# Expert weights of a two-layer mixture-of-experts backbone: one 2 MB transfer a matrix in place of two of 1 MB, in a ring of 10 places in place of 20

## The chip, the core and the metric

The kernel runs on one core of a Trainium2 chip. Its time is the device time of one execution, in microseconds. Five engines have instruction streams of their own: TensorE (PE), VectorE (DVE), ScalarE (ACT), GpSimd (POOL) and SyncE (SP), which here only issues DMA transfers. 16 DMA engines serve all queues.

## What is computed

Two layers over 1024 latent and 256 context tokens of width 1024, all in float32. Each layer has a token mixer (layer 0: grouped attention beside an mLSTM; layer 1: differential attention beside latent attention) and then a mixture of 32 experts, of which a router gives each token two. Layer 0 sends 1280 tokens through the experts, layer 1 the 1024 latent ones. The part that the change touches is this one:

```python
def expert_block(args):
    xb, e = args
    return (jax.nn.silu(xb @ w1[e]) * (xb @ w3[e])) @ w2[e]
```

w1 and w3 are 1024 x 512, w2 is 512 x 1024: 2 MB each, 6 MB an expert, 192 MB a layer. Every weight is read once.

## The kernel before

After each mixer, `mix_out` adds the output projection, computes the router's scores tile by tile and stores the rows that go to the experts. Then `ffn` opens one block with three parts.

`route` counts the tokens of each expert on DVE and makes an order of the 32 experts (`R.perm`), a table of rounds (`R.table`) and a list of rows. The experts stand in an order that mixes many and few tokens; where this text says expert 6 or expert 23, it means the place in that order, from 0. A round is 32 rows of one expert, an expert has at least two rounds. Layer 0 has 98 rounds, layer 1 has 89. Expert 3 of layer 0 has four rounds, expert 23 two and expert 24 six.

`experts` runs the rounds. POOL gathers the rows of a round with an indirect DMA from DRAM, four rounds ahead, DVE turns them, PE multiplies: `up` forms x w1 and x w3 in one product (the two matrices stand beside each other, `R.pair`), ACT and DVE make the hidden rows, and `down` multiplies them with w2, one round later. So PE's order is up(round r + 1), down(round r), up(round r + 2) and so on. ACT copies the result and stores it to DRAM from one of four buffers.

The weights come through a ring in SBUF. A transfer (`load_chunk`) is half a matrix: 8 KB for each of 128 partitions, 1 MB. An expert has six, in the order w1, w3 (first halves), w1, w3 (second halves), w2, w2. The ring has `RING` = 20 places. SP issues them in order. Place q is used again by transfer q + 20, which waits until PE has read it: PE counts `w_used` up at six matmuls of a round, four in `up` and two in `down`, and with `last` for the last round of the expert that held the place, SP waits for

```python
sp.wait_ge(w_used, last * CHUNKS + (3, 3, 5, 5, 12, 13)[chunk])
```

Count 3 comes at the middle of the last round's `up`, 5 at the first matmul of the `down` behind it, 12 within the last round's own `down`, one round later, and 13 with the next `up`. PE waits in `up` for the first halves of w1 and w3 before the first half of the product, for the second halves before the second, and in `down` for each half of w2.

Before the order of the experts is known, the weights of the first two experts (`FIXED`) are loaded: in layer 1 `mix_out` issues the first eight transfers, one a tile (`EARLY_SLOTS`), into a part of the ring that is called `w_early`; the rest of the ring is `w_ring`. At the end of layer 1 the places of the last experts take the old x (`R.x_left`), and `combine` gathers the experts' rows into the first places and adds all up.

Of the kernel before, what the change touches and what calls it, by code (L numbers as in the profile page):

```python
# [29 lines left out]
P = 128  # L30
D = 1024
# [1278 lines left out]
def mix_out(nc, g, A, layer, M, R):  # L1310
# [18 lines left out]
    with nc.cleanup_on_exit():  # L1329
# [35 lines left out]
        with nc.Block() as block:  # L1365

            @block.sync
            def _(sp):
# [932 lines left out]
def odd_mix(g, A, L):  # L2301

    M = Shared()
    M.sections = [(NTL // 2, 0, 0)]
    M.w_out = A["o_w_out"][0]
    M.x_rows = lambda t: g.x_dram[t * P + CTX:(t + 1) * P + CTX, :]
    M.x_from = M.x_rows
    M.heads, M.rows = CH, L.cat[:, :, 0:CW]
    M.gain = L.gain["o_g_sub"].unsqueeze(1).to_broadcast([P, CH, CV])
    M.gate = None  # L2310
    M.room = L.room[:, :]
    M.turned = None
    M.halves = (lambda t: L.cat[:, t, 0:CW], lambda t: L.cat[:, t, CW:])
    M.early, M.late = min(FIXED * CHUNKS, EARLY_SLOTS), ()
    return M


def route(nc, g, A, layer, R, nt, early, block):
# [49 lines left out]

    @block.sync
    def _(sp):  # L2370
        for q in range(early, fixed * CHUNKS):
            load_chunk(sp, A, layer, R, q // CHUNKS, q // CHUNKS, q % CHUNKS)
        sp.wait_ge(R.tabled, 1)
        for u in range(fixed, RING // CHUNKS):
            e = expert_of(sp, R, u)
            for q in range(u * CHUNKS, (u + 1) * CHUNKS):
                load_chunk(sp, A, layer, R, e, u, q - u * CHUNKS)

    @block.tensor
    def _(pe):  # L2380
# [152 lines left out]
    return sp.value_load(R.perm[0:1, bass.ds(u, 1)], min_val=0, max_val=NE - 1)  # L2533


def load_chunk(sp, A, layer, R, e, u, c):

    slot = (u * CHUNKS + c) % RING
    name, part = (("w1", "w3")[c % 2], c // 2) if c < 4 else ("w2", c - 4)
    src = A[name][layer, bass.ds(e, 1), :, :].rearrange("o (p c k) n -> c p (o k n)", p=P, c=2)[part]  # L2540
    sp.dma_start(R.slots[slot].rearrange("p h n -> p (h n)"), src).then_inc(R.w_in[slot], 16)


def experts(nc, g, A, layer, M, R, block):
# [32 lines left out]
    def _(sp):  # L2577

        for u in range(3, NE):
            e = expert_of(sp, R, u)  # L2580
            for c in range(CHUNKS):
                q = u * CHUNKS + c
                if q < RING:
                    load_chunk(sp, A, layer, R, e, u, c)
                    continue
                of, chunk = (q - RING) // CHUNKS, (q - RING) % CHUNKS
                if chunk == 0 or (of, chunk) == (0, 0):
                    start, more = span_of(sp, of)
                    last = start + more
                sp.wait_ge(w_used, last * CHUNKS + (3, 3, 5, 5, 12, 13)[chunk])  # L2590
                load_chunk(sp, A, layer, R, e, u, c)

        if layer:

            start, more = span_of(sp, NE - 3)
            sp.wait_ge(w_used, (start + more) * CHUNKS + 3)
            for n in range(NTL):
                sp.dma_start(R.x_left(n), M.x_rows(n)).then_inc(R.x_in, 16)

# [39 lines left out]
    def _(pe):  # L2639
        pe.sem_inc(y_out, 1)  # L2640

        def take(u, c):
            q = u * CHUNKS + c
            pe.wait_ge(R.w_in[q % RING], (q // RING + 1) * 16)

        def up(u, gb):

            pe.wait_ge(x_turned, gb + 2)
            pe.wait_ge(h_ready, gb + 1)
            for c in range(0, 4, 2):  # L2650
                take(u, c)
                take(u, c + 1)
                at = (u * CHUNKS + c) % RING
                w = R.pair(at).rearrange("p a h n -> p a (h n)")
                for kk in range(4):
                    for n in range(QU):
                        rows, k = slice(n * UNIT, (n + 1) * UNIT), 2 * c + kk
                        mm = pe.matmul(ps_h[rows, :], xT[:, k * UNIT:(k + 1) * UNIT], w[:, :, kk * DE + n * P:kk * DE + (n + 1) * P], start=k == 0, stop=k == KD - 1)  # L2658
                        if kk % 2 == 0 and n == 0:
                            mm.then_inc(w_used, 1)  # L2660
            mm.then_inc(up_done, 1)

        def down(u, now):

            pe.wait_ge(y_out, now)
            pe.wait_ge(h_turned, now)
            for i in range(2):
                take(u, 4 + i)
                w = R.slots[(u * CHUNKS + 4 + i) % RING]
                for kk in range(2):  # L2670
                    k = 2 * i + kk
                    for n in range(QU):
                        mm = pe.matmul(ps_y[n * UNIT:(n + 1) * UNIT, :], hT[:, k * UNIT:(k + 1) * UNIT], w[:, kk, n * 256:(n + 1) * 256], start=k == 0, stop=k == 3)  # L2673
                        if kk == 0 and n == 0:
                            mm.then_inc(w_used, 1)
            mm.then_inc(y_done, 1)

        pe.wait_ge(R.tabled, 1)
# [169 lines left out]
def ffn(nc, g, A, layer, M, R, nt, upto):  # L2848
    with nc.cleanup_on_exit():
        with nc.cleanup_on_exit():  # L2850
            R.list = nc.alloc_sbuf_tensor(f"list{layer}", [P, LISTW], I32)
            R.table = nc.alloc_sbuf_tensor(f"table{layer}", [P, NE + 1], I32)
            R.perm = nc.alloc_sbuf_tensor(f"perm{layer}", [P, NE], I32)
            R.ring = nc.alloc_sbuf_tensor(f"w_ring{layer}", [P, RING - len(R.early), 2, 1024], F32)
            R.slots = R.early + [R.ring[:, q, :, :] for q in range(RING - len(R.early))]
            R.work = nc.alloc_sbuf_tensor(f"work{layer}", [P, WORK], F32)
            held = len(R.early)
            R.pair = lambda q: R.early_room[:, q:q + 2, :, :] if q < held else R.ring[:, q - held:q - held + 2, :, :]
            at = (NE * CHUNKS - RING) % RING
            R.x_left = lambda n: R.slots[at + n // 2][:, n % 2, :]  # L2860
# [12 lines left out]
def build(nc, A, out, upto=99, only=None):  # L2873
# [60 lines left out]
    if upto in (5, 6, 7):  # L2934
        return
    R.w_in = [nc.alloc_semaphore(f"w_in{q}_1") for q in range(RING)]
    early = nc.alloc_sbuf_tensor("w_early", [P, EARLY_SLOTS, 2, 1024], F32)
    R.early, R.early_room = [early[:, q, :, :] for q in range(EARLY_SLOTS)], early[:, :, :, :]
    R.slots = R.early
    with nc.cleanup_on_exit():  # L2940
        L = Shared()
        L.place = early[:, :, :, :].rearrange("p a h n -> p (a h n)")
# [92 lines left out]
```

## Time and profile before

| | us |
|---|---|
| median of 3 runs | 3215.91 (3212.04 to 3218.44) |
| the profiled execution | 3215.07 |
| its span | 3213.3 |
| outside the span | 1.8 |
| PE busy | 2910.0 |
| matmuls of `up`, reading w_ring | 566.3 |
| the same, reading w_early | 146.2 |
| matmuls of `down` | 301.4 for those that read w_ring |

The profile is of one execution. Times in its rows are microseconds from the start of the span. The experts of layer 0 run from 1165.7 to about 1690, those of layer 1 from 2649.3 to 3163. A share of the DMA engines is the summed time of packets over 16 engines' time, so it can be a little over 1.

### The profile page before, as it was taken

The page shows a single profiled execution, that of the slowest core. Times are in us where ns is not written, and L with a number is a line of the kernel's source. Part 1 is how long each engine was busy: PE and PEld are TensorE (multiplying, and loading weights), DVE is VectorE, ACT ScalarE, POOL GpSimd, SP SyncE. Part 2 cuts the span into 40 slices and gives each one's busy share as a digit, 9 for nine tenths or more (in the row PEclk, how much of TensorE's full clock was granted, in tenths as well). Part 3 has the DMA queues.
Part 4 walks back from the last instruction along what each step waited for, and adds up shares of the span by engine and source line. Part 5 has one row for each costly group of instructions (what it writes and reads, how often), then busy time and mean ns, then how long its engine had stood idle before and what let it go on. Part 6 is the DMA issues. An engine that isn't in the chain of part 4 may idle for free. (4 is left out here: it accounts for less than half of the span.)

```text
span 3213.3 us, 73203 instructions
## 1 busy us (share of the span) xinstructions
PE 2910.0 (91%) x27907; PEld 1911.3 (59%) x27907; DVE 1543.0 (48%) x4548; ACT 1127.1 (35%) x2496; POOL 607.6 (19%) x834
## 2 busy tenths in 40 slices
PE   6999977889999969999995999899998959998895
PEld 3666654845554547776663455477776536785663
DVE  2333336855557742322233788666666452232223
ACT  1111124456634313333333444355553203332232
POOL 0000015700027523333230000000002003332233
PEclk8999987999999979999997999899999979999998
DMA  9500037500046499999985222200002458999997
GB/s 343 217 27 26 13 119 266 134 1 1 1 146 197 150 367 411 412 418 417 418 361 187 78 87 73 79 1 1 1 1 87 157 228 346 417 417 417 417 417 288
DMA packets 163281, 654.49 MB, mean 204 GB/s; under 512 B 24204, under 2 KB 36760, under 8 KB 113892
## 3 DMA queue, kind: packets, MB, share of 16 engines
q1 hardware_dynamic: 133060, 564.32, 45.0%
q0 software_dynamic: 19424, 56.67, 4.8%
q10 hardware_dynamic: 10560, 30.16, 2.5%
q8 instruction: 171, 2.80, 0.4%
q14 instruction: 66, 0.54, 0.0%
HBM read 576.73 MB, written 81.66 MB: 205 GB/s over the span
## 5 line engine op out<-in xcount | busy, mean ns | idle before, releaser
L2658 PE MATMUL ps_g<-w_ring,work 128*32 128x256 f32 x9632 | 566.3, 384 | 28.8 <-DMA w_ring<-in_w 17.4
L2658 PEld LDWEIGHTS ps_g<-w_ring,work 128*32 128x32 f32 x9632 | 377.5, 111 | 181.4 <-issue 37.8
L2745 DVE STREAM_TRANSPOSE work<-work 128x256 f32<-128x256 f32 x189 | 123.7, 654 | 660.4 <-PE ps_g L2658 637.6
L2711 ACT COPY work<-ps_y 32x256 f32<-32x256 f32 x760 | 276.9, 364 | 286.7 <-PE ps_y L2673 280.0
L2673 PE MATMUL ps_y<-w_ring,work 128*32 128x256 f32 x4896 | 301.4, 381 | 3.4 <-ACT work L2711 3.4
L1795 PE MATMUL of_ps_r<-w_early,cat 128*128 128x512 f32 (+1 forms) x608 | 257.2, 579 | 3.0 <-ACT cat L1878 3.0
L430 PE MATMUL ps_r<-w,hT 128*128 128x512 f32 (+1 forms) x640 | 248.8, 545 | 1.5 <-ACT hT L489 1.5
L2673 PEld LDWEIGHTS ps_y<-w_ring,work 128*32 128x32 f32 x4896 | 196.9, 111 | 75.9 <-ACT work L2711 4.3
L2606 POOL DMA_INDIRECT work<-f_dram,ex_idx x200 | 205.4, 1027 | 170.5 <-POOL ex_idx L2603 167.6
L2705 ACT ACTIVATE work<-ps_g 128x128 f32<-128x128 f32 x192 | 53.6, 279 | 513.6 <-PE ps_g L2658 507.0
L1795 PEld LDWEIGHTS of_ps_r<-w_early,cat 128*128 128x128 f32 x608 | 115.5, 194 | 126.8 <-issue 123.1
L430 PEld LDWEIGHTS ps_r<-w,hT 128*128 128x128 f32 x640 | 120.0, 191 | 114.0 <-issue 106.5
L1478 PE MATMUL mo_ps_o<-mo_w,mo_cT 128*128 128x512 f32 x416 | 186.0, 599 | 1.4 <-DMA mo_w<-in_e_w_out 0.9
L2614 POOL COPY work<-work 128x256 f32<-128x256 f32 x192 | 76.9, 401 | 536.8 <-DVE work L2745 393.8
L2658 PE MATMUL ps_g<-w_early,work 128*32 128x256 f32 x2336 | 146.2, 396 | 29.5 <-DMA w_early<-in_w 18.4
L2251 DVE TENSOR_SCALAR_CACHE_REDUCE w_early<-oa_ps_s 128x512 f32<-128x512 f32 (+1 forms) x288 | 158.9, 598 | 20.3 <-PE oa_ps_s L2165 17.6
L2220 ACT ACTIVATE w_early<-w_early,oa_mins 128x1280 f32<-128x1280 f32 x96 | 131.0, 1365 | 66.2 <-DVE oa_mins L2257 66.2
L441 PEld LDWEIGHTS ps_ab<-hT,w 128*128 128x128 f32 x1280 | 144.5, 192 | 4.8 <-issue 4.8
L441 PE MATMUL ps_ab<-hT,w 128*128 128x128 f32 x1280 | 144.5, 275 | 0.0
L1478 PEld LDWEIGHTS mo_ps_o<-mo_w,mo_cT 128*128 128x128 f32 x416 | 78.9, 192 | 100.5 <-issue 98.2
L2658 PEld LDWEIGHTS ps_g<-w_early,work 128*32 128x32 f32 x2336 | 93.3, 114 | 71.5 <-issue 37.0
L2228 ACT COPY w_early<-oa_ps_t 128x512 f32<-128x512 f32 (+1 forms) x192 | 96.6, 513 | 96.9 <-PE oa_ps_t L2178 96.3
(496 smaller groups left out, 4439.0 us busy)
## 6 DMA issues: line engine op xcount, KB each, us to landing
w_ring<-in_w SPq DMA_DIRECT2D x304, 1024.0 KB
w_early<-in_w SPq DMA_DIRECT2D x80, 1024.0 KB
ml_staging<-in_w_ada SPq DMA_DIRECT2D x12, 2048.0 KB
y_dram<-work ACTq DMA_DIRECT2D x190, 128.0 KB
y_dram<-zeros POOLq DMA_DIRECT2D x2, 9216.0 KB, 44.7
mo_wa<-in_w_ada SPq DMA_DIRECT2D x16, 1024.0 KB, 5.8
f_dram<-mo_f SPq DMA_DIRECT2D x18, 512.0 KB, 2.9
w<-in_e_w_in SPq DMA_DIRECT2D x2, 4096.0 KB
```

The costliest lines, as they stand in the source:

```text
L430: mm = pe.matmul(ps_r[:, n, 0:cols[1] - cols[0]], hT[:, h, k, :], w[:, k, cols[0]:cols[1]], start=k == 0, stop=k == KD - 1)
L441: mm = pe.matmul(ps_ab[:, h, half, (cc % 4) * P:(cc % 4) * P + P], w[:, k, Z0 + cc * P:Z0 + (cc + 1) * P], hT[:, h, k, :], start=k == 0, s ...
L1478: mm = pe.matmul(ps_o[:, half * 512:(half + 1) * 512], row, w[:, k, half * 512:(half + 1) * 512], start=k == 0, stop=k == KD - 1)
L1795: mm = pe.matmul(ps_r[:, bank[m], 0:b - a], hT[:, n % 2, k, :], w[:, k, a:b], start=k == 0, stop=k == KD - 1)
L2220: act.activation(sx[:, n % 3, part, :], sx[:, n % 3, part, :], ACT.Exp, scale=-1.0, bias=mins[:, n % 3, part, 3:4], accum_out=sums[:, n % ...
L2228: act.copy(pT[:, J % 3, kts[0] * P:(kts[-1] + 1) * P], ps_t[:, (NG_ * J + gi) % 2, 0:len(kts) * P]).then_inc(t_out, 1)
L2251: dve.tensor_scalar(sx[:, n % 3, part, a:b], ps_s[:, k % 2, part, 0:b - a], -SCALE[units[n][1]], BIG, ALU.mult, ALU.min, accum_out=mins[:, ...
L2606: pool.indirect_dma_start(out=xg[:, at * 256:(at + 1) * 256], out_offset=None, in_=R.f_dram.rearrange("t (q d) -> (t q) d", q=QU), in_offs ...
L2658: mm = pe.matmul(ps_h[rows, :], xT[:, k * UNIT:(k + 1) * UNIT], w[:, :, kk * DE + n * P:kk * DE + (n + 1) * P], start=k == 0, stop=k == KD ...
L2673: mm = pe.matmul(ps_y[n * UNIT:(n + 1) * UNIT, :], hT[:, k * UNIT:(k + 1) * UNIT], w[:, kk, n * 256:(n + 1) * 256], start=k == 0, stop=k == 3)
L2711: w = act.copy(y[b * UNIT:(b + 1) * UNIT, n * 256:(n + 1) * 256], ps_y[n * UNIT:(n + 1) * UNIT, :])
L2745: dve.transpose(xT.rearrange("p (k t) -> p k t", k=KD), xs.rearrange("p (r k) -> p k r", k=KD)).then_inc(x_turned, 1)
```

## The change

A transfer is a whole matrix, 2 MB, one run of 16 KB for each partition. The ring has 10 places (`RING`) of 2 MB, so it holds 20 MB as before. An expert has three transfers (`PIECES`). `order_of` says in which order: w1, w3, w2, but w2, w1, w3 where w1 and w3 would not stand beside each other: with w1 in the last place of the ring (experts 3, 13 and 23), and in layer 1 also with w1 in the last place of `w_early`, which holds 4 (experts 1, 11, 21 and 31). PE still counts six times a round. A place with w1 or w3 is given back at count 5, one with w2 at 13. PE waits once in `up`, for both matrices, and once in `down`. In layer 1 `mix_out` issues four early transfers, at every second tile. The wait ahead of the copies of x is for count 5 in place of 3.

```diff
-RING = 20
-CHUNKS = 6
+RING = 10
+PIECES = 3
+WAITS = 6
 FIXED = 2
-EARLY_SLOTS = 8
+EARLY_PIECES = 4
...
-                    if n < M.early:
-                        load_chunk(sp, A, layer, R, n // CHUNKS, n // CHUNKS, n % CHUNKS)
+                    if n % 2 and n // 2 < M.early:
+                        load_piece(sp, A, layer, R, n // 2 // PIECES, n // 2)
...
-def load_chunk(sp, A, layer, R, e, u, c):
-
-    slot = (u * CHUNKS + c) % RING
-    name, part = (("w1", "w3")[c % 2], c // 2) if c < 4 else ("w2", c - 4)
-    src = A[name][layer, bass.ds(e, 1), :, :].rearrange("o (p c k) n -> c p (o k n)", p=P, c=2)[part]
-    sp.dma_start(R.slots[slot].rearrange("p h n -> p (h n)"), src).then_inc(R.w_in[slot], 16)
+def order_of(layer, u):
+
+    first = u * PIECES % RING
+    apart = first == RING - 1 or layer and first == EARLY_PIECES - 1
+    return ("w2", "w1", "w3") if apart else ("w1", "w3", "w2")
...
+def load_piece(sp, A, layer, R, e, q):
+
+    name = order_of(layer, q // PIECES)[q % PIECES]
+    src = A[name][layer, bass.ds(e, 1), :, :].rearrange("o (p k) n -> p (o k n)", p=P)
+    sp.dma_start(R.pieces[q % RING], src).then_inc(R.w_in[q % RING], 16)
...
-                sp.wait_ge(w_used, last * CHUNKS + (3, 3, 5, 5, 12, 13)[chunk])
-                load_chunk(sp, A, layer, R, e, u, c)
+                    last, held = start + more, of
+                sp.wait_ge(w_used, last * WAITS + (13 if name == "w2" else 5))
+                load_piece(sp, A, layer, R, e, q)
...
-            for c in range(0, 4, 2):
-                take(u, c)
-                take(u, c + 1)
-                at = (u * CHUNKS + c) % RING
-                w = R.pair(at).rearrange("p a h n -> p a (h n)")
...
+            w = R.pair(take(u, "w1"), take(u, "w3"))
+            for k in range(KD):
+                for n in range(QU):
...
-            for i in range(2):
-                take(u, 4 + i)
-                w = R.slots[(u * CHUNKS + 4 + i) % RING]
...
+            w = R.pieces[take(u, "w2")]
```

How the transfers stand on SP, for expert 6 of layer 0. perm0 and table0 are the tables of `route`, and the semaphore that each transfer waits for is w_used, under the name that its number had in an earlier part of the program. Before:

```order
L2533 TENSOR_LOAD perm0
L2533 ISA x2
L2590 REGISTER_ALU
L2541 ISA [waits ml_sw_ready]
L2541 DMA w_ring0<-in_w1 128x2048
L2590 REGISTER_ALU
L2541 DMA w_ring0<-in_w3 128x2048 [waits ml_sw_ready]
L2573 TENSOR_LOAD table0
L2573 ISA x2
L2590 ISA
L2541 ISA [waits ml_sw_ready]
```

After, the same expert:

```order
L2553 ISA [waits ep_dve_step]
L2553 DMA w_ring0<-in_w1 128x4096
L2585 TENSOR_LOAD table0
L2585 ISA x2
L2602 ISA
L2553 DMA w_ring0<-in_w3 128x4096 [waits ep_dve_step]
L2602 REGISTER_ALU
L2553 DMA w_ring0<-in_w2 128x4096 [waits ep_dve_step]
```

The table is read again between w1 and w3, since w3 now takes the place of a matrix of expert 3 (its w2), and w1 that of expert 2's w2.

Expert 31 of layer 1, the last one, after the change; before, its six transfers stood in the order of the first block above, w1 and w3 ahead of w2:

```order
L2553 DMA w_early<-in_w2 128x4096
L2585 TENSOR_LOAD table1
L2585 ISA x2
L2602 ISA
L2553 DMA w_ring1<-in_w1 128x4096 [waits ep_dve_step]
L2553 DMA w_ring1<-in_w3 128x4096 [waits ep_dve_step]
```

w2 has moved ahead of w1 and w3, and goes to the last place of w_early.

PE in a round of expert 1 or 2 of layer 0, before (the names in the waits are again older ones of the same semaphores):

```order
L2658 MATMUL ps_g0<-w_ring0,work0 32x256 [waits const_in,vec_in,ex0_h_ready]
L2658 MATMUL ps_g0<-w_ring0,work0 32x256 x15
L2658 MATMUL ps_g0<-w_ring0,work0 32x256 [waits w_in1,w_in0]
L2658 MATMUL ps_g0<-w_ring0,work0 32x256 x15
```

and after:

```order
L2667 MATMUL ps_g0<-w_ring0,work0 32x256 [waits ep_x_in1,ep_x_in0,mo0_ada_in1]
L2667 MATMUL ps_g0<-w_ring0,work0 32x256 x31
```

The wait for weights in the middle of the product is gone; all of it stands at the first matmul.

## Rows read from the trace of the kernel before

**Rows 1.** The page, its parts 1 and 2 (40 equal slices).

```profile
PE 2910.0 (91%) x27907; PEld 1911.3 (59%) x27907; DVE 1543.0 (48%) x4548; ACT 1127.1 (35%) x2496; POOL 607.6 (19%) x834
...
DMA  9500037500046499999985222200002458999997
GB/s 343 217 27 26 13 119 266 134 1 1 1 146 197 150 367 411 412 418 417 418 361 187 78 87 73 79 1 1 1 1 87 157 228 346 417 417 417 417 417 288
```

**Rows 2.** The chain that ended last: start us, us, what.

```profile
2641.21 6.73 DMA work<-f_dram,ex_idx
...
2899.77 31.48 DMA w_ring<-in_w
...
3149.21 3.03 PE ps_g L2658 x32
3152.24 2.32 PE ps_y L2673 x32
...
3167.97 1.90 DMA y_dram<-work
```

**Rows 3.** Busy time of each engine by stretches; the first line names the columns.

```profile
core 0: us, PE busy (x) PEld busy (x) DVE busy (x) ACT busy (x) POOL busy (x), PEclk, DMA share, GB/s
1181.00:1186.00 5.00, 5.00 (x100) 3.02 (x96) 1.53 (x4) 1.74 (x5) 1.61 (x3) 1.00 0.11 40
...
1236.00:1243.00 7.00, 7.00 (x137) 4.97 (x131) 1.54 (x4) 2.77 (x8) 2.64 (x4) 1.00 0.95 365
...
1350.00:1450.00 100.00, 100.00 (x1859) 71.70 (x1852) 29.13 (x76) 33.94 (x98) 31.63 (x58) 1.00 1.02 417
...
1550.00:1650.00 100.00, 96.16 (x1752) 68.06 (x1752) 27.97 (x73) 31.88 (x92) 29.16 (x55) 0.98 1.01 418
...
2653.00:2660.00 7.00, 5.76 (x88) 3.12 (x84) 1.52 (x4) 0.28 (x1) 4.05 (x7) 0.86 0.13 37
...
3000.00:3100.00 100.00, 90.94 (x1565) 60.06 (x1557) 25.64 (x67) 27.91 (x81) 26.17 (x49) 0.93 1.01 417
```

**Rows 4.** DMA queues in 10 to 20, 1130 to 1140, 1260 to 1360 and 2950 to 3050: packets, MB, share.

```profile
DMA packets 1722, 3.92 MB, mean 392 GB/s; under 512 B 64, under 2 KB 64, under 8 KB 1722
q1 hardware_dynamic: 1722, 3.92, 103.9%
...
DMA packets 587, 4.28 MB, mean 428 GB/s; under 512 B 64, under 2 KB 64, under 8 KB 64
q1 hardware_dynamic: 586, 4.28, 101.6%
...
q1 hardware_dynamic: 5018, 36.54, 88.2%
...
q8 instruction: 9, 0.15, 0.6%
...
q1 hardware_dynamic: 5230, 38.11, 91.9%
```

**Rows 5.** SP's timeline from 1185, 1237.5 and 1245.3: start, length, what, how many issues.

```profile
1185.82 3.30 SPq L2541 DMA_DIRECT2D w_ring<-in_w  x4
...
1237.79 3.15 SPq L2541 DMA_DIRECT2D w_ring<-in_w  x4
...
1245.46 1.06 SPq L2541 DMA_DIRECT2D w_ring<-in_w  x2
```

**Rows 6.** PE's timeline, experts 23 and 24 of layer 0: start, length, what, [idle before, by whom].

```profile
1539.60 3.66 PE L2658 MATMUL ps_g<-w_ring,work 128*32 128x256 f32 x64
...
1544.78 3.66 PE L2658 MATMUL ps_g<-w_ring,work 128*32 128x256 f32 x64
...
1552.59 3.53 PE L2658 MATMUL ps_g<-w_ring,work 128*32 128x256 f32 x32 [2.41 <-DMA w_ring<-in_w]
1557.55 1.93 PE L2658 MATMUL ps_g<-w_ring,work 128*32 128x256 f32 x32 [1.43 <-DMA w_ring<-in_w]
1559.27 1.94 PE L2673 MATMUL ps_y<-w_ring,work 128*32 128x256 f32 x32
```

**Rows 7.** PE's waits in layer 0 (1170 to 1690), then layer 1: us, times, longest.

```profile
PE ps_g L2658 <- DMA w_ring<-in_w: 5.8, 3, 2.4
...
PE ps_g L2658 <- DMA w_early<-in_w: 18.4, 7, 4.2
PE ps_g L2658 <- DMA w_ring<-in_w: 11.6, 4, 3.7
```

More of the change, by code:

```diff
@@ L2313, in odd_mix @@
     M.halves = (lambda t: L.cat[:, t, 0:CW], lambda t: L.cat[:, t, CW:])
-    M.early, M.late = min(FIXED * CHUNKS, EARLY_SLOTS), ()
+    M.early, M.late = min(FIXED * PIECES, EARLY_PIECES), ()
     return M
@@ L2580, in _ @@
             e = expert_of(sp, R, u)
-            for c in range(CHUNKS):
-                q = u * CHUNKS + c
+            held = None
+            for q in range(u * PIECES, (u + 1) * PIECES):
                 if q < RING:
-                    load_chunk(sp, A, layer, R, e, u, c)
+                    load_piece(sp, A, layer, R, e, q)
                     continue
-                of, chunk = (q - RING) // CHUNKS, (q - RING) % CHUNKS
-                if chunk == 0 or (of, chunk) == (0, 0):
+                of, name = (q - RING) // PIECES, order_of(layer, (q - RING) // PIECES)[(q - RING) % PIECES]
+                if of != held:
                     start, more = span_of(sp, of)
-                    last = start + more
-                sp.wait_ge(w_used, last * CHUNKS + (3, 3, 5, 5, 12, 13)[chunk])
-                load_chunk(sp, A, layer, R, e, u, c)
+                    last, held = start + more, of
+                sp.wait_ge(w_used, last * WAITS + (13 if name == "w2" else 5))
+                load_piece(sp, A, layer, R, e, q)
         if layer:
             start, more = span_of(sp, NE - 3)
-            sp.wait_ge(w_used, (start + more) * CHUNKS + 3)
+            sp.wait_ge(w_used, (start + more) * WAITS + 5)
             for n in range(NTL):
@@ L2640, in _, with take @@
         pe.sem_inc(y_out, 1)
-        def take(u, c):
-            q = u * CHUNKS + c
+        def take(u, name):
+            q = piece_of(layer, u, name)
             pe.wait_ge(R.w_in[q % RING], (q // RING + 1) * 16)
+            return q % RING
         def up(u, gb):
@@ L2649, in up @@
             pe.wait_ge(h_ready, gb + 1)
-            for c in range(0, 4, 2):
-                take(u, c)
-                take(u, c + 1)
-                at = (u * CHUNKS + c) % RING
-                w = R.pair(at).rearrange("p a h n -> p a (h n)")
[L2655 to L2660, printed above, removed]
+            w = R.pair(take(u, "w1"), take(u, "w3"))
+            for k in range(KD):
+                for n in range(QU):
+                    rows = slice(n * UNIT, (n + 1) * UNIT)
+                    mm = pe.matmul(ps_h[rows, :], xT[:, k * UNIT:(k + 1) * UNIT], w[:, :, k * DE + n * P:k * DE + (n + 1) * P], start=k == 0, stop=k == KD - 1)
+                    if k % 2 == 0 and n == 0:
+                        mm.then_inc(w_used, 1)
             mm.then_inc(up_done, 1)
@@ L2666, in down @@
             pe.wait_ge(h_turned, now)
-            for i in range(2):
-                take(u, 4 + i)
-                w = R.slots[(u * CHUNKS + 4 + i) % RING]
[L2670 to L2675, printed above, removed]
+            w = R.pieces[take(u, "w2")]
+            for k in range(DE // P):
+                for n in range(QU):
+                    mm = pe.matmul(ps_y[n * UNIT:(n + 1) * UNIT, :], hT[:, k * UNIT:(k + 1) * UNIT], w[:, k * D + n * 256:k * D + (n + 1) * 256], start=k == 0, stop=k == DE // P - 1)
+                    if k % 2 == 0 and n == 0:
+                        mm.then_inc(w_used, 1)
             mm.then_inc(y_done, 1)
@@ L2853, in ffn @@
             R.perm = nc.alloc_sbuf_tensor(f"perm{layer}", [P, NE], I32)
-            R.ring = nc.alloc_sbuf_tensor(f"w_ring{layer}", [P, RING - len(R.early), 2, 1024], F32)
-            R.slots = R.early + [R.ring[:, q, :, :] for q in range(RING - len(R.early))]
+            held = len(R.early)
+            ring = nc.alloc_sbuf_tensor(f"w_ring{layer}", [P, RING - held, 4096], F32)
+            R.pieces = R.early + [ring[:, q, :] for q in range(RING - held)]
+            R.pair = lambda a, b: R.early_room[:, a:b + 1, :] if b < held else ring[:, a - held:b - held + 1, :]
             R.work = nc.alloc_sbuf_tensor(f"work{layer}", [P, WORK], F32)
[L2857 to L2860, printed above, removed]
+            R.slots = [piece.rearrange("p (h a n) -> p h a n", h=2, n=1024)[:, h, :, :] for piece in R.pieces for h in range(2)]
+            at = (NE - 3) * PIECES % RING
+            R.x_left = lambda n: R.slots[2 * at + n // 2][:, n % 2, :]
             R.x_in = nc.alloc_semaphore(f"x_left_in{layer}")
@@ L2936, in build @@
     R.w_in = [nc.alloc_semaphore(f"w_in{q}_1") for q in range(RING)]
-    early = nc.alloc_sbuf_tensor("w_early", [P, EARLY_SLOTS, 2, 1024], F32)
-    R.early, R.early_room = [early[:, q, :, :] for q in range(EARLY_SLOTS)], early[:, :, :, :]
-    R.slots = R.early
+    early = nc.alloc_sbuf_tensor("w_early", [P, EARLY_PIECES, 4096], F32)
+    R.early, R.early_room = [early[:, q, :] for q in range(EARLY_PIECES)], early[:, :, :]
+    R.pieces = R.early
     with nc.cleanup_on_exit():
         L = Shared()
-        L.place = early[:, :, :, :].rearrange("p a h n -> p (a h n)")
+        L.place = early[:, :, :].rearrange("p a n -> p (a n)")
         L.go = nc.alloc_sbuf_tensor("go", [P, GO_N], F32)
```

11 lines of the change are left out of this document (6 added, 5 removed).

## The prediction

> **What bounds the kernel now.** I read the page first: TensorE is busy for 91% of the span, and in the two expert stages (slices 15 to 20 and 34 to 39) the DMA engines are at 9 tenths and 367 to 418 GB/s [rows 1]. A busy TensorE beside busy DMAs says that both are near their limit there, so I went to three finer views. The table by stretches shows the DMA share at 1.01 to 1.02 and 417 or 418 GB/s in the later stretches of both layers, with TensorE busy for 96 to 100 us of 100 in layer 0 and for 91 in layer 1 [rows 3]. TensorE's waits say who ends them: 5.8 us for weights in layer 0, 18.4 and 11.6 us in layer 1 [rows 7]. The chain runs through TensorE's rounds until 2899 and then through weight transfers again and again, the last one ending at 3149.2, and from there to the end nothing else waits for weights [rows 2]. So layer 1 ends when its last weights come, and layer 0 when expert 24's weights have come (1557.55 [rows 6]) plus rounds that stand back to back. A round costs 5.18 us: 3.45 us up, 1.73 us down (1539.60 to 1544.78 [rows 6]).
>
> **The packets.** Both kernels bring the same 402.7 MB of weights. Now a packet is 8 KB, after it 16 KB, half as many. What is a packet's own cost? With 2 KB packets (10 to 20 us: 1722 packets for 3.92 MB) the engines moved 392 GB/s at a share of 1.04, with 8 KB packets (1130 to 1140 us) 428 GB/s [rows 4]. For 8 KB an engine thus takes 16 x 8192 / 392 = 334 ns in four packets and 306 ns in one: 28 ns for three packets more, 9.3 ns each. A 2 MB piece is 8 packets an engine in place of 16, and one completion in place of two: 8 x 9.3 + 9 = 84 ns less. The weights have about 0.9 of the engines (88.2% and 91.9% [rows 4]), so a piece comes 0.09 us sooner. No 16 KB load stands in the trace: from below the gain may be nil (the own cost is hidden, or the piece is cut up again), from above the saturated stretch (418 GB/s) also gets back what it lacks to the fill's 428, 2.4% beside the 1.5% of the packets, which is 0.22 us of the 5.5 that a piece takes. I take 0.09, since it is worked out from like packets.
>
> The same stretch sets what a page says against what a row says. The Trainium skill (DMA: Bandwidth & Descriptors, Bandwidth, Measured) gives a DMA of 1 MB 341 GB/s and one of 16 MB 425 GB/s. By that, 2 MB transfers would be clearly faster; by the row, where 1 MB transfers queue behind one another, 417 GB/s are there already, and the trace does not agree that 1 MB costs so much.
>
> **The ring, start of each layer.** A place is given back when w_used reaches a count. The first half of w1 and w3 waited for +3, inside the round; a whole matrix waits for +5, the first product of down: 2 matmul groups or 1.6 us later. That is when the ring is full and DMA idle (share 0.11 at 1181 to 1186, 0.13 at 2653 to 2660 [rows 3]; the first give-back is at 1185.82 [rows 5]), so both layers start their saturated part 1.6 us late. In layer 1 expert 4's w3 then waits for expert 1's w2, 0.6 us more.
>
> **The ring, w2 first.** Experts 3, 13, 23 (and 1, 11, 21, 31 in layer 1) load w2 ahead of w1 and w3. A w2 place is free at +13, which is 6.9 us after the up product of the expert's last round. Ten places on, this meets a second matrix of the next expert: SP stands at expert 6's w3 for expert 3's w2, and expert 6's w2 and all of 7 are queued behind it. Before, the four transfers that fit there were issued from 1237.79 [rows 5], just as the DMA ran dry (share 0.95 at 1236 to 1243 [rows 3]). Expert 3's last chunk is given back with the second of the two issues from 1245.46 [rows 5], 1246.2. The DMA engines have nothing for the time between: layer 0 is 1246.2 - 1237.8 = 8.4 us late from here (the 1.6 us are within it, for this point hangs on TensorE, not on the queue). At expert 16 (from 13) the queue still holds work, and in layer 1 expert 6's wait falls on a full queue; I cost those at nothing. If they were not covered, 5 us each.
>
> **Layer 0, sum.** From expert 6 to the last matrix of expert 23 there are 52 pieces, 52 x 0.09 = 4.7 us won back: 8.4 - 4.7 = 3.7 us late. That matrix mattered little before: it landed two transfers ahead of 1552.5, each 2.87 us (100 us / 34.8 MB [rows 4]), so at 1546.8, and up had begun at 1539.60 [rows 6] with a quarter of the weights. Now w2 is first and up(23) needs all three: 1546.8 + 3.7 = 1550.5. After such a wait the product runs slow (3.53 us against 1.93 for 32 matmuls [rows 6]; the granted clock is 0.98 in such a stretch, 1.00 without [rows 3]): 1550.5 + 3.45 + 1.6 = 1555.6, then 1.73 + 3.45 + 1.73 to 1562.5, when expert 24's pair (1557.5 + 3.5 = 1561) is there. Its up ends at 1565.9, before at 1559.27. Behind it TensorE has no idle time to give: **+6.7 us**.
>
> **Layer 1, sum.** The last landed pair is at 3149.21 [rows 2], expert 31's w2 two transfers of 2.75 us later, 3154.7. Expert 31 is w2 first: its up waits for everything. 3154.7 + 1.6 + 0.6 - 85 x 0.09 = 3149.2; up takes 3.45 + 1.1 (3.03 against 1.93 [rows 2, 6]) to 3153.8, before 3152.24. **+1.6 us**. Had it kept w1, w3, w2 it would be 5.5 us less: the new order costs most of what the packets win.
>
> **The first gather.** TensorE's first round waits for the gather of its rows, 6.73 us behind the weights in layer 1 [rows 2]; a store that meets no weights lands in 1.90 us [rows 2]. The 4.8 us between are spent behind 8 KB packets. With 16 KB packets it is between nothing more and 4.8 us more. It is on the path in both layers (what gives places back is TensorE's time), and I take the middle, 2.4 us each: **+4.8 us**. Later gathers are issued four rounds (20.7 us) ahead, and stores have four buffers, which hides even 12 us.
>
> By the Trainium skill (DMA: Bandwidth & Descriptors, Queues, rings and completion order) an engine drains a whole packet of 9 to 17 descriptors of one ring before it serves the next ring. By that rule bigger descriptors would lengthen the gather by the upper end. The trace shows the wait, not its unit.
>
> What else moves is off the path: four early pieces at every second tile in place of eight, SP's fewer issues and table loads, and the copies of x, 1.6 us later and not read before the combine. All of it hides behind queues that are full or 15 us idle. TensorE's matmuls and shapes are the same.
>
> **Total**: 6.7 + 1.6 + 4.8 = +13.1 us on the profiled execution's 3215.07 is 3228.2; the median stands 0.8 us above that execution: **3229 us**. A measurement of this kernel tells about 0.2% (6.4 us) from no change.
>
> **Rivals.**
> *The engines win more* (ends faster). Each piece gains 0.22 us, and the gather stays as it is. Layer 0: 8.4 - 11.4 = -3.0, up(23) starts at 1543.8, up(24) ends at 1559.3, no change. Layer 1: 2.2 - 18.7 = -16.5, up(31) starts at 3138.2 and ends at 3142.8, 9.5 sooner: 3206. It is faster by over 0.2% from 0.20 us a piece on. For it: the DMA share is 1.02 in saturation, so whatever the packets cost there is a gain. Against: the fill has no other queue beside it, and larger packets don't take the gathers and stores away. The skill's table above leans this way. 12%.
> *A middle one*: 0.16 us a piece and the gather as it is: layer 0 8.4 - 8.3, which ends up(24) at 1562.3, +3.0; layer 1 2.2 - 13.6, -4.4; 3215. 22% for within 0.2%.
> *The pieces are not whole*: each row is cut in two 8 KB packets again, or their cost was hidden. Then nothing pays for the ring: layer 0 +11.3, layer 1 +9.2, gather +4.8: 3241. Nothing in the trace excludes it. 14%.
> *16 KB packets are slow*: the only ones in the trace, instruction fetches, took 0.6% x 1600 us / 9 = 1.07 us each [rows 4], where two of 8 KB take 0.62. Over 192 pieces of 8 packets each that would be 192 x 8 x 0.45 = 690 us. Their target is another one, so 4%.
> *Forecast*: 48%.
>
> **How the numbers follow.** Slower: 48 + 14 + 4 = 66%. Same 22%, faster 12%. The range must leave out no more than 20%: the slow packets (4), the far half of the fastest rival (8) and the end of the uncut one (5) stay out, 3208 to 3243.
>
> **What would show it.** Right: SP's issue of expert 6's w3 near 1246 + the gather's delay, and a hole in the DMA share there; TensorE's wait ahead of expert 23 and of expert 31 in one piece; q1 with 24,576 data packets fewer; GB/s of 421 to 424 in saturation. The gather's landing in layer 1 says 7, 9 or 11.5. Wrong: 430 GB/s or more, a first give-back that DMA does not wait for, or TensorE's stretch 1450 to 1550 without a new wait.

## The result and the profile after

| | before | after |
|---|---|---|
| median, us | 3217.77 (3212.04 to 3221.35, 8 runs) | 3228.22 (3226.94 to 3233.33, 8 runs) |
| the profiled execution, its span | 3215.07, 3213.3 | 3226.94, 3225.1 |

The ratio is 1.0039, with a 95% interval from 1.0027 to 1.0051: slower by 10.5 us in the medians (which alone would give 1.0032, inside the interval). The forecast was 3229, in a range from 3208 to 3243.

The page of the kernel after, parts 1, 2 and 3 (3 names queues, packets, MB, share):

```profile
PE 2902.1 (90%) x27907; PEld 1878.7 (58%) x27907; DVE 1547.4 (48%) x4548; ACT 1124.6 (35%) x2496; POOL 603.7 (19%) x834
...
GB/s 342 216 27 26 13 111 266 140 1 1 1 151 194 149 360 384 423 421 423 423 355 188 72 92 72 79 1 1 1 1 87 144 244 339 423 421 423 424 422 256
...
q1 hardware_dynamic: 105412, 564.31, 44.1%
```

From the third of layer 0's expert slices on, and in layer 1's full ones, the rate is 421 to 424 GB/s, where before had 412 to 418 [rows 1], for the same bytes: the weights come faster and the kernel is slower. Layer 0's second expert slice has 384 against 411. Queue q1 of the kernel before:

```profile
q1 hardware_dynamic: 133060, 564.32, 45.0%
```

Now it has 27648 packets fewer: 192 matrices of 128 packets, and 3072 more, which are 16 for each of the 192 transfers that are gone, as the completions on 16 engines would make.

Stretches of the kernel after, columns as in [rows 3]:

```profile
1181.00:1186.00 5.00, 5.00 (x98) 2.99 (x92) 1.39 (x5) 1.73 (x5) 1.61 (x3) 1.00 0.25 72
1186.00:1191.00 5.00, 5.00 (x100) 3.01 (x96) 1.35 (x5) 1.67 (x5) 1.60 (x3) 1.00 0.18 52
1236.00:1243.00 7.00, 7.00 (x136) 5.10 (x132) 1.75 (x5) 2.00 (x6) 1.60 (x3) 1.00 1.00 418
1243.00:1251.00 8.00, 8.00 (x156) 5.67 (x151) 2.87 (x8) 3.08 (x9) 2.78 (x6) 1.00 0.25 76
1350.00:1450.00 100.00, 99.80 (x1852) 71.48 (x1848) 29.02 (x76) 32.83 (x95) 30.54 (x58) 1.00 1.01 422
...
3000.00:3100.00 100.00, 87.10 (x1572) 57.73 (x1568) 24.61 (x65) 28.81 (x84) 26.69 (x49) 0.93 1.01 423
```

The fourth row is the hole that the new order makes: for 8 us the engines carry 76 GB/s. The same stretch before:

```profile
1243.00:1251.00 8.00, 8.00 (x155) 5.70 (x150) 2.65 (x7) 2.02 (x6) 2.20 (x5) 1.00 1.00 397
```

SP's timeline of the kernel after says why (start, length, what, how many issues; the first give-back, expert 6's w1, and expert 6's w3 with its w2):

```profile
1191.17 0.82 SPq L2553 DMA_DIRECT2D w_ring<-in_w  x2
...
1229.40 0.33 SPq L2553 DMA_DIRECT2D w_ring<-in_w  x1
...
1249.98 1.74 SPq L2553 DMA_DIRECT2D w_ring<-in_w  x2
```

The issue of 1237.79 [rows 5] is now at 1249.98. Of these 12.2 us, 2.4 are the stage's own later start (below), 1.4 the gather's, and the rest, 8.4, is the wait for expert 3's w2 together with the later count at which places are given back.

TensorE's timeline of the kernel after at experts 23 and 24, to set beside [rows 6]:

```profile
1545.99 1.94 PE L2679 MATMUL ps_y<-w_ring,work 128*32 128x256 f32 x32
1553.08 6.22 PE L2667 MATMUL ps_g<-w_ring,work 128*32 128x256 f32 x64 [5.15 <-DMA w_ring<-in_w]
...
1560.83 3.64 PE L2667 MATMUL ps_g<-w_ring,work 128*32 128x256 f32 x64
...
1566.04 3.66 PE L2667 MATMUL ps_g<-w_ring,work 128*32 128x256 f32 x64
```

Before, expert 23 did not wait, and expert 24 waited twice. Now one wait ahead of expert 23 covers both.

TensorE's waits for weights in layer 1 of the kernel after (us, times, longest), to set beside [rows 7]:

```profile
PE ps_g L2667 <- DMA w_early<-in_w: 23.3, 3, 12.9
PE ps_g L2667 <- DMA w_ring<-in_w: 13.4, 2, 9.4
```

Eleven waits of 30.0 us have become five of 36.7 us. The longest in w_ring is expert 31's, in one piece. The chain of the kernel after has the same members as that of before [rows 2], of which three:

```profile
2650.43 7.62 DMA work<-f_dram,ex_idx
...
3128.18 30.90 DMA w_ring<-in_w
3159.21 5.29 PE ps_g L2667 x64
```

The first gather takes 7.62 us where it took 6.73, and the chain now comes to its last weights at 3159.1, where the last pair of before was there at 3149.21 [rows 2].

**A measure for the experiments.** Something ahead of the experts that no edit touches moves by more than some of the effects sought: POOL's first gather was issued between 1154.12 and 1162.74 us in the fourteen profiled executions of this case. So I read the expert stages by themselves: from the first instruction of POOL's first gather (0.8 to 0.9 us ahead of its DMA's row) to the end of the layer's last up product. The rows for this of layer 0, before and after (columns as in [rows 6]):

```profile
1158.11 1.16 POOL L2606 DMA_INDIRECT work<-f_dram,ex_idx  x1 [0.99 <-POOL ex_idx L2603]
...
1680.85 3.66 PE L2658 MATMUL ps_g<-w_ring,work 128*32 128x256 f32 x64
```

```profile
1160.52 1.16 POOL L2618 DMA_INDIRECT work<-f_dram,ex_idx  x1 [0.99 <-POOL ex_idx L2615]
...
1690.55 3.66 PE L2667 MATMUL ps_g<-w_ring,work 128*32 128x256 f32 x64
```

That is 527.3 and 534.6 us. All kernels (one profiled execution each; the ratio is of the timed runs to those of the kernel before on the same chip):

| kernel | layer 0 | layer 1 | ratio, 95% interval |
|---|---|---|---|
| before | 527.3 | 517.6 | 1 |
| after | 534.6 | 520.1 | 1.0039 (1.0027 to 1.0051) |
| p8: after with 8 KB packets | 536.3 | 526.2 | 1.0042 (1.0030 to 1.0055) |
| b_late: before, whole matrices given back | 529.9 | 518.7 | 1.0005 (0.9995 to 1.0016) |
| b_w2: before, w2 first | 534.8 | 520.9 | 1.0045 (1.0033 to 1.0058) |
| ord0: after, w2 never first in layer 0 | 530.6 | 521.3 | 1.0014 (1.0001 to 1.0027) |
| w2_at_3: ord0, w2 first at expert 3 | 534.9 | 520.1 | 1.0033 (1.0019 to 1.0048) |
| w2_at_23: ord0, w2 first at expert 23 | 528.4 | 520.4 | 1.0015 (1.0005 to 1.0024) |
| ord: ord0, and expert 31 of layer 1 | 530.2 | 515.0 | 1.0016 (1.0005 to 1.0027) |
| hold: after, gathers ahead of weights | 528.7 | 522.6 | 1.0020 (1.0012 to 1.0029) |
| best: ord with a shorter hold | 524.7 | 511.2 | 0.9983 (0.9975 to 0.9992) |
| best2: best, one gather awaited | 525.2 | 511.2 | 0.9965 (0.9953 to 0.9977) |
| b_hold: before with best's hold | 529.1 | 515.0 | 0.9986 (0.9977 to 0.9995) |
| b_hold2: before with best2's hold | 526.3 | 514.3 | 0.9973 (0.9963 to 0.9983) |

How far the stage measure can be trusted shows where kernels share a layer's code: 520.1, 521.3, 520.1 and 520.4 in layer 1, 530.6 and 530.2 in layer 0. So a difference of 1 us or less says nothing, and one of 2 us little. The stages are not the whole time either. Between them, from layer 0's last up product to layer 1's first gather, no edit acts, and yet this stretch takes 954.6 to 961.5 us. The two longest are those of ord0 and ord (961.5 and 961.3; before 956.7, after 956.2), and no run tells whether that is chance.

### The profile page after: what moved, and what is told of

It is laid out like the page before. It is cut to its first block and busy times, and to the rows that moved or that the text cites. A ratio compares the mean times of both kernels' runs of the same rounds, so it can differ in the third digit from the quotient of the medians.

```text
span 3225.1 us, 72647 instructions
## 1 busy us (share of the span) xinstructions
PE 2902.1 (90%) x27907; PEld 1878.7 (58%) x27907; DVE 1547.4 (48%) x4548; ACT 1124.6 (35%) x2496; POOL 603.7 (19%) x834
## 5 line engine op out<-in xcount | busy, mean ns | idle before, releaser
L2667 PE MATMUL ps_g<-w_ring,work 128*32 128x256 f32 x9600 | 559.8, 384 | 36.1 <-DMA w_ring<-in_w 23.4
L2667 PEld LDWEIGHTS ps_g<-w_ring,work 128*32 128x32 f32 x9600 | 366.9, 111 | 200.3 <-issue 46.5
L2679 PEld LDWEIGHTS ps_y<-w_ring,work 128*32 128x32 f32 x4928 | 189.6, 110 | 78.2 <-ACT work L2717 2.2
```

## Experiments: the packets

p8 keeps everything of the kernel after, but leaves 8 floats free between the halves of a row in the ring, so a row can't be one packet.

```diff
-    src = A[name][layer, bass.ds(e, 1), :, :].rearrange("o (p k) n -> p (o k n)", p=P)
+    src = A[name][layer, bass.ds(e, 1), :, :].rearrange("o (p c k) n -> p c (o k n)", p=P, c=2)
...
-            ring = nc.alloc_sbuf_tensor(f"w_ring{layer}", [P, RING - held, 4096], F32)
+            ring = nc.alloc_sbuf_tensor(f"w_ring{layer}", [P, RING - held, 2, 2048 + 8], F32)
```

> The changed kernel (3228 us) with its order, ring and waits, but each row of a matrix lands in two halves with 32 bytes between them in the ring, so that the packets are 8 KB again. Theory: the 16 KB packets win 0.09 us a piece, about 4.7 us in layer 0 and 7.6 us in layer 1, and lengthen each first gather by about 1.4 us. So this kernel takes 3228 + 12.3 - 2.8 = about 3238 us, saturated stretches fall back to 417 GB/s, the first gathers to 6.2 to 6.7 us. Rival, that the rate comes from the larger transfer (one completion for two) and not from the packets: 3225 to 3228 us and 423 GB/s. Rival, that a layer's end does not hang on the DMA rate: 423 falls to 417 and the time stays at 3226 to 3230 us.

Stretch and queue of 2950 to 3050, in the kernel after (first fence) and in p8:

```profile
DMA packets 4100, 42.32 MB, mean 423 GB/s; under 512 B 863, under 2 KB 871, under 8 KB 1731
...
q1 hardware_dynamic: 2649, 38.63, 91.2%
```

```profile
DMA packets 6355, 41.78 MB, mean 418 GB/s; under 512 B 832, under 2 KB 840, under 8 KB 1688
...
q1 hardware_dynamic: 4950, 38.15, 91.8%
```

With the same transfers of 2 MB the rate falls back to the 417 or 418 GB/s of before as soon as the packets are 8 KB. So the rate comes with the packet and not with the transfer. The Trainium skill (DMA: Bandwidth & Descriptors, Bandwidth, Measured) lets the rate of DMAs issued from GpSimd rise with the size of a transfer, from 341 GB/s at 1 MB to 425 at 16 MB; for SP's transfers that queue behind one another the runs don't agree: 1 MB and 2 MB of 8 KB packets have the same rate.

In the stages, p8 against the kernel after, the larger packets win 1.7 us in layer 0 and 6.1 in layer 1. TensorE's first product comes 1.1 and 1.2 us sooner in p8, by its gather; from that product on the win is 2.8 and 7.3 us, where I had reckoned 4.7 and 7.6. The timed runs do not bear the size out: p8's median is 3230.58, not 3238, and so nearest to the second rival (3226 to 3230), and 1.0042 and 1.0039 differ by 0.03%, with about 0.17% of uncertainty, where the stages say 0.24%. The rate is shown, its worth in the whole kernel rests on one profiled execution of each.

## Experiments: the order and the give-back

b_late and b_w2 put one part of the change each into the kernel before, with its 1 MB transfers.

```diff
-                sp.wait_ge(w_used, last * CHUNKS + (3, 3, 5, 5, 12, 13)[chunk])
+                sp.wait_ge(w_used, last * CHUNKS + (5, 5, 5, 5, 13, 13)[chunk])
```

> The kernel before, but every half matrix is given back only when the whole matrix would be (counts 5, 5, 5, 5, 13, 13). Read by the trace, from the first gather's issue to the last up product (before: 527.3 in layer 0, 517.6 in layer 1). Theory: the first give-back comes 1.6 us later and both layers keep that: 528.5 to 529.5 and 518.5 to 520. Rival, that the slack of 5 us in the DMA at the start or a full queue later takes it back: 527 to 528 and 517 to 518.

b_late adds 2.6 us in layer 0 and 1.1 in layer 1; its time can't be told from that of before (1.0005). The reckoned 1.6 lies between.

b_w2 loads w2's halves first where the changed kernel loads w2 first:

```diff
+def turned(layer, u, c):
+    first = u * CHUNKS % RING
+    return (c + 4) % CHUNKS if first == RING - 2 or layer and first == EARLY_SLOTS - 2 else c
```

> The kernel before with its 1 MB transfers and its own counts, but with w2's halves first for the same experts as in the changed kernel (3, 13, 23; in layer 1 also 1, 11, 21, 31). Theory: the order alone makes the hole at expert 6 and the wait for w2 at expert 31: 533 to 535 us in layer 0 and 522 to 524 in layer 1 (before 527.3 and 517.6; the changed kernel with 8 KB packets 536.3 and 526.2). Rival, that the order costs only together with the late give-back of whole matrices: at most 2 us in each layer.

It adds 7.5 us in layer 0, as expected, and 3.3 in layer 1, where 4.4 to 6.4 was expected, and its ratio, 1.0045, is as high as the whole change's. So the order alone, with 1 MB transfers, makes a loss of this size. The sums: in layer 0 2.6 + 7.5 = 10.1 beside 9.0 in p8, which has both; in layer 1 1.1 + 3.3 = 4.4 beside 8.6. The 4.2 us that are left in layer 1 I put down to the one wait for whole matrices: b_w2 can begin expert 31 with its first halves. No run took that step alone.

ord0 undoes the order in layer 0, in the changed kernel. Its places stand in memory so that neighbours in the ring are at most two apart, and w1 and w3 make one operand anywhere.

```diff
+WHERE = (0, 2, 4, 6, 8, 9, 7, 5, 3, 1)
...
+    if not layer:
+        return ("w1", "w3", "w2") if WHERE[first] < WHERE[(first + 1) % RING] else ("w3", "w1", "w2")
...
+                R.pieces = [ring[:, WHERE[q], :] for q in range(RING)]
+                R.pair = lambda a, b: ring[:, WHERE[a]:WHERE[b] + 1:WHERE[b] - WHERE[a], :]
```

> The changed kernel, but in layer 0 w2 is never ahead: the ring's places stand in another order in memory (neighbours at most two apart), so that w1 and w3 are one operand for every expert. Theory: SP no longer stands at expert 6's w3 (it is issued about 8 us sooner than at 1250.0, with no hole in the DMA), and the product of expert 23 starts without w2. Layer 0's last up product ends 5 to 9 us sooner: 3219 to 3223 us. Rival, that the wait for whole matrices or the late give-back sets layer 0's end and the order costs nothing: 3227 to 3229 us.

Layer 0's stage is 4.0 us shorter, 1 us short of the low end of what was expected; the time, 3221.62 (1.0014), is in the range. SP's issue of expert 6's w3 and w2 and the stretch that had the hole, in ord0:

```profile
1236.54 1.09 SPq L2556 DMA_DIRECT2D w_ring<-in_w  x2
...
1243.00:1251.00 8.00, 8.00 (x155) 5.69 (x148) 1.97 (x5) 3.18 (x9) 2.67 (x5) 1.00 1.01 424
```

The issue comes 82.4 us behind that of the first gather, in the kernel after 89.5 us: the order alone takes 7.0 us of the 8.4.

Which of the experts pays? w2_at_3 and w2_at_23 put w2 first at one expert each.

```diff
+        return ("w2",) + pair(first + 1) if u in (3,) else pair(first) + ("w2",)
```

> As ord0, but in layer 0 expert 3 alone has w2 first. Read by the trace, from the first gather's issue to layer 0's last up product (changed kernel 534.6, ord0 530.6). Theory: the hole in the DMA at expert 6 is back (its w3 issued at the give-back of expert 3's w2, about 90 us after the gather's issue in place of 83), and the pieces stay 2 to 3 us late up to expert 24: 532.5 to 533.5 us. Rival, that the hole is won back before it counts: 530 to 531 us.

> As ord0, but in layer 0 expert 23 alone has w2 first. Theory by ord0's trace: TensorE waits about 5 us at expert 23 and then little at expert 24, where ord0 waits 8.0 us; the two waits are for the same stream, so this costs 0 to 1 us: 530.5 to 531.5 us from the first gather's issue to the last up product. Rival, that waiting for a third piece adds its whole 5.5 us less what is hidden, as the prediction reckoned: 533 to 536 us.

w2_at_3 has the hole again (first fence), w2_at_23 has not (second):

```profile
1243.00:1251.00 8.00, 8.00 (x154) 5.64 (x148) 2.58 (x8) 3.19 (x9) 3.07 (x6) 1.00 0.33 76
```

```profile
1243.00:1251.00 8.00, 8.00 (x153) 5.64 (x149) 1.97 (x5) 3.19 (x9) 2.87 (x6) 1.00 1.02 391
```

TensorE's timeline of w2_at_23, expert 23's first product and expert 24's:

```profile
1547.03 5.24 PE L2671 MATMUL ps_g<-w_ring,work 128*32 128x256 f32 x64 [6.12 <-DMA w_ring<-in_w]
...
1558.99 3.65 PE L2671 MATMUL ps_g<-w_ring,work 128*32 128x256 f32 x64
```

Expert 3 alone brings all of it back: 534.9 us, more than the 532.5 to 533.5 expected, and the same as the changed kernel's 534.6. Expert 23 alone costs nothing: 528.4, where 530.5 was expected and ord0 has 530.6 (why it should be 2.2 us shorter than ord0 no run tells). It waits at 1547.03 for its whole set, and expert 24's products then stand back to back (1558.99), where ord0 starts expert 23 almost at once and waits at 24 for the next pair. TensorE's timeline of ord0:

```profile
1536.30 3.66 PE L2670 MATMUL ps_g<-w_ring,work 128*32 128x256 f32 x64 [0.23 <-DMA w_ring<-in_w]
...
1553.17 6.30 PE L2670 MATMUL ps_g<-w_ring,work 128*32 128x256 f32 x64 [6.29 <-DMA w_ring<-in_w]
```

Both wait for one stream, whose last pair decides. That w2 comes first there costs nothing that this measure shows.

ord gives expert 31 of layer 1 its w1 and w3 first too. They lie in two tensors, so its up product is two products of 128 columns.

```diff
-    apart = first in (RING - 1, EARLY_PIECES - 1)
+    apart = first in (RING - 1, EARLY_PIECES - 1) and u < NE - 1
```

> As ord0, and in layer 1 the last expert alone (31) keeps w1, w3, w2; its two matrices then lie in two tensors, so the up product of its rounds is two products of 128 columns each (up to 1 us a round more, two rounds). Theory: up(31) starts two thirds of its wait in, one transfer sooner, 5 us: 3214 to 3219 us. Rival, that layer 1's end hangs on the last w2 in any case: at most 2 us under ord0.

Layer 1's stage is 5.1 us shorter than the changed kernel's (515.0 against 520.1) and 6.3 shorter than ord0's, as expected (5). TensorE's timeline of ord shows the last wait at 4.71 us in place of 9.41:

```profile
3150.67 3.01 PE L2671 MATMUL ps_g<-w_early,work 128*32 128x128 f32 x64 [4.71 <-DMA w_ring<-in_w]
3153.38 2.65 PE L2671 MATMUL ps_g<-w_ring,work 128*32 128x128 f32 x64
```

The median did not follow: 3221.75 where 3214 to 3219 was expected, beside ord0's 3221.62, with ranges of 14 to 17 us in both. The profiled execution's span is 3.5 us shorter than ord0's (3215.9 against 3219.4). By the timed runs this gain is open; by the stage it is there. With the order undone in both places ord's stages take 1045.2 us together, those of before 1044.9 and those of after 1054.7. So what ord still loses in the timed runs (1.0016, some 5 us) is not in the stages; its stretch between them is 4.6 us longer than that of before.

## Experiments: the first gather

hold has SP wait for the second gather before it issues expert 2's matrices.

```diff
         sp.wait_ge(R.tabled, 1)
+        sp.wait_ge(R.gathered[1], 16)
```

> The changed kernel, but SP issues expert 2's matrices and expert 3's first only when the second gather has landed, so that the first gathers meet no weights. Theory: the first gather lands in 2 to 3 us in place of 7.6, TensorE's first round, the first give-back and each layer's end come 4 to 5 us sooner, since DMA was idle for longer than that before the first give-back: 3228 - 9 = about 3219 us. Rival, that the four pieces held back make the queue late for good: 3226 to 3230 us or more.

The median is 3222.4, between the theory's 3219 and the rival's 3226. Layer 0 wins 5.9 us, layer 1 loses 2.5: each theory holds in one layer. Layer 1 of hold (DMA share and GB/s are the last two columns):

```profile
2630.00:2640.00 10.00, 5.76 (x87) 5.16 (x91) 9.44 (x34) 0.00 (x0) 0.00 (x0) 0.50 0.01 2
2640.00:2650.00 10.00, 4.01 (x72) 2.65 (x68) 1.98 (x7) 0.00 (x0) 4.31 (x9) 0.84 0.12 34
```

SP's timeline of hold, the four pieces held back and the first give-back:

```profile
2649.17 2.99 SPq L2555 DMA_DIRECT2D w_ring<-in_w  x4
2664.41 17.60 SPq L2555 DMA_DIRECT2D w_early<-in_w  x4
```

SP stood while the engines idled for nearly 20 us. Four pieces need four times 2.1 MB at 423 GB/s, 20 us, so they ended behind the first give-back, 15 us after the first of these issues. What came sooner at TensorE came later in the queue.

best therefore holds back only the last two pieces in layer 1 (expert 2's w2 and the first of expert 3, which there is its w2 and not, as the expectation has it, w1), on top of ord:

```diff
+                if q == (fixed * PIECES, RING - RING // 5)[layer]:
+                    sp.wait_ge(R.gathered[1], 16)
```

> The order of the kernel ord (w2 last in all of layer 0 and for layer 1's expert 31), and the first gathers meet no weights: SP issues expert 2's matrices only when the second gather has landed in layer 0, in layer 1 only expert 2's w2 and expert 3's w1 wait for it. Theory: in layer 1 the kernel hold gave back what it won since four pieces came 10 us late and the fill ended behind the first give-back; two pieces end before it. From the first gather's issue to the last up product 525 to 527 us in layer 0 and 510 to 512 in layer 1 (ord: 530.2 and 515.0), the time 3210 to 3213 us. Rival, that layer 1 is set by the queue whatever comes early: 514 to 516 us there and 3215 to 3218 us.

> The kernel before with the same two holds, nothing else. Theory: its first gathers land in 2 to 3 us in place of 6.2 and 6.7, and each layer ends 2 to 4 us sooner (527.3 and 517.6 us from the first gather's issue to the last up product become 524 and 515): 3210 to 3213 us. If the version best is not faster than this one, the larger packets bring nothing that the smaller ones can't have.

best comes out as expected, within 0.3 us: 524.7 and 511.2 us, 3210.08. b_hold reaches 3212.23 and has 515.0 in layer 1, as expected, but its layer 0 is no shorter than that of before (529.1, expected 524): its fill ends behind the first give-back, as in hold's layer 1.

That alone can't be the reason, for in layer 0 of hold and of best, too, the fill ends some 4 to 5 us behind their own first give-back, and these stages win 5.9 and 5.5 us. What sorts the cases is the first give-back of the same kernel without the hold. Counted by q1's packets, the fill of layer 0 ends about 31 us behind the gather's issue in hold (the kernel after gives back at 30.6) and 30 in best (ord: 31.0), but about 30.6 in b_hold, where the kernel before gives back at 27.7, and 28 in b_hold2. (In b_hold that is some 6 us behind its own first give-back at 24.7, not the 8.6 that the expectation of b_hold2 starts from.) In hold's layer 1 it ends at about 29, against 25.8 in the kernel after. Where the fill ends some 3 us later than that give-back, the stage grows by 1.8 and 2.5 us. These are readings of one execution each; no run varied this alone.

best2 and b_hold2 wait for the first gather only.

```diff
-                    sp.wait_ge(R.gathered[1], 16)
+                    sp.wait_ge(R.gathered[0], 16)
```

> The version best, but the transfers that are held back wait for the first gather only, not for the second, which was issued 2.2 us later. Theory: DMA idles 2.2 us less at the start and the second gather is still in time (its transfer is under way when the weights come): layer 0 523 to 524.5 us (best 524.7), layer 1 509 to 511 (511.2), the time 3207 to 3210 us. Rival, that the second gather now queues behind 16 KB packets and TensorE waits for it: 1 to 4 us more than best.

> The kernel before with the hold of best2. Theory: b_hold's layer 0 ended its fill 8.6 us behind the first give-back and so won nothing (529.1 against 527.3); with 2.2 us less idle it comes to 526 to 528, layer 1 to 513 to 515: 3209 to 3213 us, 3 us or more above best2. Rival, that the hold does the same for both and the larger packets nothing: the two within 1 us.

best2's stages are best's within 1 us, so the 2.2 us of idle time are not won. The rival had TensorE wait for the second gather. TensorE's timeline in layer 1 of best2 (first fence, cut at 2656) and of best:

```profile
2648.18 4.91 PE L2683 MATMUL ps_g<-w_early,work 128*32 128x256 f32 x64 [6.02 <-DVE work L2767]
2655.75 0.63 PE L2683 MATMUL ps_g<-w_early,work 128*32 128x256 f32 x7 [2.65 <-DVE work L2762]
```

```profile
2649.94 6.60 PE L2683 MATMUL ps_g<-w_early,work 128*32 128x256 f32 x64 [6.01 <-DVE work L2767]
2657.79 3.66 PE L2683 MATMUL ps_g<-w_early,work 128*32 128x256 f32 x64 [1.24 <-DVE work L2762]
```

The wait ahead of the second product is longer in best2 only because the first product was shorter: the second starts 7.57 us behind the first, in best 7.85. POOL copies the second gather's rows 10.26 us behind the first gather's issue in both. So the second gather is in time in both, and the rival did not come; why the idle time is not won no run tells.

b_hold2 wins 2.8 us in layer 0 on b_hold. The medians are 3208.95 for best2 and 3208.66 for b_hold2: both beat both kernels of this case, by 0.35% and 0.27% of the time before, and they can't be told from each other. The larger packets and the coarse ring, with the order undone, leave 4.2 us in the stages (1036.4 against 1040.6), and nothing that the timed runs confirm.

## Why the prediction came out

The time, 3228.22 against 3229, rests on steps that missed as well as on steps that held.

- **The ring's hole, held.** 8.4 us at expert 6 was reckoned and 8.4 is in the trace, of which 7.0 by the order (against ord0) and the rest by the later count. w2_at_3 shows it as the cause of what the order costs in layer 0: w2 first at expert 3 brings back 4.3 us of the stage, and the order as a whole costs 4.0 in the changed kernel. w2 first at expert 13, which makes the wait at 16, costs nothing, as reckoned: w2_at_3 is without it and as long as the changed kernel. The like wait at layer 1's expert 6 had no run of its own.
- **w2 first at expert 23, fell.** The step was "now w2 is first and up(23) needs all three", and layer 0's +6.7 was built on it. The places came out: up(23) starts at 1553.08; without 2.4 us for the later stage and 1.4 for the gather that is 1549.3 (reckoned 1550.5). up(24) ends at 1569.49, without the same 3.8 us at 1565.7 (reckoned 1565.9). From TensorE's first product to the last the layer is 5.9 us longer (6.7). But w2_at_23 shows that the third piece is not what sets the end: without it TensorE waits for expert 24's pair instead. Of the two costs that I added up, the hole and the third piece, the hole alone makes the order's 4.0 to 4.3 us. The other 3.3 us of the layer's 7.3 are in ord0 too (530.6 against 527.3), with the longer gather and the later give-back. The total came out since the end hangs on the stream, and the stream was late by the hole in either reckoning: expert 24's pair, which the prediction had at 1561, ends with the slow product (3.45 + 1.6) at 1566.1, beside its 1565.9.
- **The packets, held in kind, the size in layer 0 too high.** 0.09 us a piece gave 421 to 424 GB/s, and 421 to 424 it is. The part of it that reaches TensorE is, by the stages, 2.8 us in layer 0 (reckoned 4.7) and 7.3 in layer 1 (7.6), by p8; the timed runs did not bear it out.
- **The give-back.** 1.6 us was reckoned in each layer; by b_late 2.6 and 1.1.
- **Layer 1.** From TensorE's first product on it is 1.6 us longer, as reckoned, and the sentence that the order at expert 31 costs 5.5 us has 5.1 to 6.3 in the stages. But the sum held no term for the start with half a matrix, which may be worth up to 4.2 us.
- **The first gather, mis-sized.** The term was +2.4 in each layer, the middle of 0 to 4.8. It is 1.4 in layer 0 (POOL's copy behind it starts 7.82 us after the issue, before 6.41) and 0.9 in layer 1 (7.62 against 6.73): +2.3 for both in place of +4.8. The Trainium skill (DMA: Bandwidth & Descriptors, Queues, rings and completion order) has an engine drain a whole packet of descriptors of one ring before the next. By that rule descriptors twice as long would take each gather to the upper end, +4.8 in each layer; the trace does not agree, +0.9 and +1.4.
- **The sum.** 9.8 us of stages (7.3 + 2.5) for 13.1 reckoned. That the median is within 1 us of the forecast is partly luck. 2.4 us of the profiled difference of 11.9 lie ahead of the experts, where the start of the stage moves by 8.6 us between executions of kernels that are alike there. And the forecast added 13.1 us to a median of 3215.91, while the kernel before came out at 3217.77 in the larger number of runs: the medians differ by 10.5 us.
- **Two readings.** The 34.8 in the prediction's transfer time is the number of 1 MB transfers in 36.54 MB (1.049 MB each), not the MB of rows 4. Slice 34 of the page, which it counts to the full ones, has a DMA share of 8 tenths and 346 GB/s. Neither changes a term.

Of the rivals, *the pieces are not whole* describes p8: it priced +11.3 and +9.2 for the two layers without the gather, p8 has +9.0 and +8.6, and p8's gather is no more than 0.4 us longer than before.

## What to carry to other kernels

Coarser pieces in a ring cost where a place is given back late just when the queue runs dry: look for the stretch where the DMA share drops, and which give-back ends it, before counting what the rate gains. Here two waits on one stream did not add up; the last piece that the stream owed set the end. A latency ahead of a stage (here a gather behind a full queue) was worth 0.27% of the kernel before, and holding transfers back for it won only where the fill still ended by about the first give-back of the kernel without the hold.

## What the runs showed of the hardware

- A 16 KB packet costs less than two of 8 KB: 423 against 418 GB/s in otherwise like kernels (after and p8), at a DMA share of 1.01 in both.
- A small gather behind 16 KB packets took 7.62 us, behind 8 KB packets 6.73: it grew by 0.9 us where the packets doubled. With no weights in the queues it had landed within 3.2 us: POOL's copy of its rows starts without a wait in hold:

```profile
2643.21 1.08 POOL L2620 DMA_INDIRECT work<-f_dram,ex_idx  x1 [0.93 <-POOL ex_idx L2617]
...
2646.41 0.40 POOL L2628 COPY work<-work 128x256 f32<-128x256 f32 x1
```

- After waits of 4 to 13 us for weights TensorE's next product of 64 matmuls of 256 columns takes 4.9 to 6.3 us in place of 3.66, and the granted clock of the stretch with expert 23's wait of layer 1 (3000 to 3100) is 0.93, where the stretch from 1350 to 1450 without waits has 1.00. Such a wait costs 1.3 to 2.6 us more than itself.
